# Hybrid decoder step on 8 cores: prompt attention with two heads per step in 64x64 and 128x64 tiles, sample attention in four 32-column tiles, sums of exponentials added on VectorE

**Profiler page.** The page is one execution under the profiler, slowest core; times in us unless marked ns, Lnnn a source line. Parts: engine busy times, 40 slices in busy tenths (PEclk is TensorE's granted clock), DMA queues, the critical chain, the costliest instruction groups (busy, mean ns, idle before and its releaser), DMA issues.

```text
span 559.7 us, 10675 instructions; the slowest of 8 cores (553.6 to 559.7 us)
## 1 busy us (share of the span) xinstructions
PE 535.4 (96%) x4222; PEld 518.8 (93%) x4222; DVE 351.3 (63%) x698; ACT 285.4 (51%) x605; POOL 115.6 (21%) x164
## 2 busy tenths in 40 slices
PE   4989999999899999999999999999999999999983
PEld 4989999999658899999999999999999999999982
DVE  0057885535551223389988857658537999885664
ACT  1134322134325466558878764611055888875452
POOL 4007888037500001520000001210043000001111
PEclk9989999999999999999999999999999999999997
DMA  8797012013440032767777765689885888884851
GB/s 258 232 326 256 27 54 79 2 26 95 127 181 1 2 116 111 234 220 263 266 264 263 259 238 215 228 310 310 275 286 213 301 279 276 276 286 166 189 192 42
DMA packets 17939, 108.39 MB, mean 194 GB/s; under 512 B 2716, under 2 KB 4108, under 8 KB 5728
## 3 DMA queue, kind: packets, MB, share of 16 engines
q1 hardware_dynamic: 16576, 104.60, 55.7%
q0 software_dynamic: 1312, 3.09, 2.1%
HBM read 106.19 MB, written 1.50 MB: 192 GB/s over the span
## 4 chain that ended last, share of the span: by engine, by line
PE 84%; DMA 6%; DVE 5%; issue 1%; POOL 1%; ACT 1%; SPq 0%; POOLq 0%; ACTq 0%; DVEq 0%
PE PS L661 28%; PE PS L646 15%; PE PS L662 11%; DMA RINGW<-in_w_stream 6%; PE PS L675 6%; PE PS L674 6%; PE PS L676 6%; PE PS L839 4%; PE PS L827 3%; DVE Z L1436 1%; DVE RINGL L1177 1%; DVE MX L1328 1%; PE PS L831 1%; POOL SUMS L601 1%; PE PS L799 1%
## 5 line engine op out<-in xcount | busy, mean ns | idle before, releaser
L1177 DVE TENSOR_TENSOR RINGL<-RINGW,WHI 128x1024 fp32r<-128x1024 f32 x122 | 148.2, 1227 | 33.0 <-ACT WHI L1085 33.0
L661 PE MATMUL PS<-X,WHI 128*128 128x302 f32 (+1 forms) x640 | 156.7, 339 | 0.1
L662 PE MATMUL PS<-X,RINGL 128*128 128x152 f32 (+1 forms) x640 | 147.6, 231 | 0.0
L1085 ACT CAST WHI<-RINGW 128x1024 fp32r<-128x1024 f32 x124 | 127.9, 1045 | 5.3 <-DMA RINGW<-in_w_stream 5.3
L662 PEld LDWEIGHTS PS<-X,RINGL 128*128 128x128 f32 x640 | 122.4, 191 | 0.0
L661 PEld LDWEIGHTS PS<-X,WHI 128*128 128x128 f32 x640 | 120.7, 189 | 0.3 <-DVE X L1428 0.2
L661 PE MATMUL PS<-H,WHI 128*128 128x302 f32 (+1 forms) x352 | 86.6, 339 | 1.5 <-DVE RINGL L1177 1.5
L662 PE MATMUL PS<-H,RINGL 128*128 128x152 f32 (+1 forms) x352 | 81.3, 231 | 0.0
L661 PEld LDWEIGHTS PS<-H,WHI 128*128 128x128 f32 x352 | 66.4, 189 | 1.9 <-DVE RINGL L1177 1.9
L662 PEld LDWEIGHTS PS<-H,RINGL 128*128 128x128 f32 x352 | 67.4, 191 | 0.0
L1071 ACT ACTIVATE PT<-PS,NEGC 128x143 f32<-128x143 f32 x72 | 27.2, 380 | 31.6 <-PE PS L831 30.6
(11 more groups left out here) (261 smaller groups left out, 1056.7 us busy)
## 6 DMA issues: line engine op xcount, KB each, us to landing
RINGW<-in_w_stream SPq DMA_DIRECT2D x88, 1024.0 KB, 6.1
XCARAW<-in_x_keys SPq DMA_DIRECT2D x2, 1064.0 KB, 9.6
XCBRAW<-in_x_keys SPq DMA_DIRECT2D x2, 1064.0 KB, 7.5
WKRAW<-in_w_k SPq DMA_DIRECT2D x2, 1024.0 KB, 17.1
WVRAW<-in_w_v SPq DMA_DIRECT2D x1, 1040.0 KB, 10.8
WVRAW<-in_w_v SPq DMA_DIRECT2D x2, 520.0 KB, 13.5
RINGW<-in_w_stream SPq DMA_DIRECT2D x2, 512.0 KB, 8.0
CST<-in_consts SPq DMA_DIRECT2D x1, 1019.5 KB, 10.9
```

The costliest lines, as they stand in the source:

```text
L661: pe.matmul(PS[:, bank(g), 0:2 * n], WHI[:, no % HRING, i % HTL, :], x[:, k, 0:2 * n], start=k == 0, stop=False)
L662: m = pe.matmul(PS[:, bank(g), 0:n + n % 2], low_place(i // PT_)[:, i % PT_, :], x[:, k, 0:n + n % 2], start=False, stop=k == last)
L1085: act.copy(WHI[:, SPLIT_NO[hf] % HRING], raw_half(place, hf)).then_inc(w_hi, 1)
L1177: return dve.tensor_tensor(out, raw, hi.bitcast(F32), ALU.subtract)
```

**Old kernel.**

- time, median of 3 runs (lowest to highest): 562.71 us (562.02 to 567.37)
- profiled execution: its own time: 561.64 us
- profiled execution: span of the slowest core (all cores): 559.7 us (553.6 to 559.7)
- TensorE matmul busy: 535.4 us (96%)
- VectorE busy: 351.3 us (63%)
- ScalarE busy: 285.4 us (51%)
- GpSimd busy: 115.6 us (21%)
- share of TensorE in the chain that ended last: 84%
- granted TensorE clock, mean of the cores: 0.991 to 0.996
- stretch 168.0 to 219.8 us, the attention loop: TensorE matmul, weight load, VectorE, ScalarE busy: 51.80, 46.45, 11.90, 29.70 us

**Computes.**

```python
def fox_attend(q, c_q, pos_q, k, v, c_k, pos_k):
    s = jnp.einsum('bqhd,bkhd->bhqk', q, k).astype(jnp.float32) * (HEAD_DIM_B ** -0.5)
    bias = jnp.transpose(c_q, (0, 2, 1))[:, :, :, None] - jnp.transpose(c_k, (0, 2, 1))[:, :, None, :]
    mask = pos_k[None, :] <= pos_q[:, None]
    s = jnp.where(mask[None, None], s + bias, -jnp.inf)
    p = jax.nn.softmax(s, axis=-1)
    return jnp.einsum('bhqk,bkhd->bqhd', p.astype(v.dtype), v)
...
# the sample: 512 cached keys and 8 new ones, 8 queries, 8 heads
att = fox_attend(q, c_all[:, past:], pos_s_q, k_all, v_all, c_all, pos_s_k)
mix_s = jnp.concatenate([conv_out, att.reshape(db, ds, ATT_B_CH)], axis=-1) @ w_out_even[i]
```

**Modification.** The prompt's loop has 36 steps, one for each pair of heads and key block. Scores are four products of 64x64 tiles (two heads by two halves of the keys), values two products of 128x64 tiles, one for each head. The key bias and the maxima come in by one bf16 product for each head, whose left side CBX (the key sums split in three bf16 parts) is made on GpSimd and whose right side RR is made on VectorE. One exp without a bias covers both heads. VectorE adds the exponentials over the 9 key blocks in ESUM, and a product with ones gives the sums once for each pair. The sample's scores and values are taken in four tiles of 32 columns, one for each pair of heads. The transposes of the key sums (`sums_of_keys`) fall away.

Lines that are taken out in longer runs are left out here; they stand in the kernel above.

```diff
-        QBD, o = at("QBD", o, [P, HT, NH * NQ])
+        QBD, o = at("QBD", o, [P, HT, 4 * NQ])
...
-        NEGC, o = at("NEGC", o, [P, NSLOT * NH])
...
+        PT, o = at("PT", z_at + 2 * KT * N0 * 4 + 4 * 192 * 4, [P, 4, 2, PQ])
+        ESUM, o = at("ESUM", o, [P, 2, 2, PQ])
         RC, o = at("RC", o, [P, 2, PQ])
+        PTS, o = at("PTS", o, [P, (NPAGE + 1) * P])
...
+            gp.tensor_copy(RR[0:96], const("nsel", 96).unsqueeze(2).to_broadcast([96, NH, PQ])).then_inc(rr_set, 1)
+            gp.wait_ge(rr_set, 1)
...
+            gp.wait_ge(cnrm_ready, 1)
+            gp.wait_ge(cb_ready, 2)
+            gp.tensor_tensor(CR[:], LFT[:, 0:NKEY], CB[0:NH, 0:NKEY], ALU.subtract).then_inc(cbx_step, 1)
+            gp.tensor_copy(CBX[0:NH, 0:NKEY], CB[0:NH, 0:NKEY]).then_inc(cbx_ready, 1)
+            gp.wait_ge(cbx_step, 3)
+            gp.tensor_copy(CRM[:], CR[:]).then_inc(cbx_step, 1)
+            gp.wait_ge(cbx_step, 4)
+            gp.wait_ge(cbx_ready, 1)
+            gp.tensor_copy(CBX[32:32 + NH, 0:NKEY], CRM[:]).then_inc(cbx_ready, 1)
+            gp.wait_ge(cbx_ready, 2)
+            gp.tensor_tensor(CBX[64:64 + NH, 0:NKEY], CR[:], CRM[:], ALU.subtract).then_inc(cbx_ready, 1)
...
             def sample_scores(u):
-                base, rows = 6, NH * NQ
+                base = 6
                 pe.wait_ge(kp_in, 16 * NPAGE)
                 pe.wait_ge(cs_ready, 2)
-                pe.wait_ge(negc_ready, 1)
                 pe.wait_ge(cmean_ready, 1)
                 pe.wait_ge(cvar_ready, 1)
                 for b, lo, hi in key_parts((NPAGE + 1) * P):
-                    out = PS[0:rows, base + b, 0:hi - lo]
+                    out = PS[:, base + b, 0:hi - lo]
                     for c in range(HT):
                         k = KTP[:, :, c * PAGE:(c + 1) * PAGE] if b == 0 else KTR[:, c, MCOL:NKP]
-                        pe.matmul(out, QBD[:, c, :], k, start=c == 0, stop=False)
+                        pe.matmul(PS[32 * c:32 * (c + 1), base + b, 0:hi - lo], QBD[:, c, :], k, start=True, stop=False)
                     m = pe.matmul(out, const("nbds"), CSP[:, lo:hi], start=False, stop=b == 0)
                     if b == 0:
                         maxima_turned()
                     else:
-                        m = pe.matmul(out, IDN[:, 0:rows], const("ms"), start=False, stop=True)
+                        m = pe.matmul(out, IDN, const("ms"), start=False, stop=True)
                 m.then_inc(mx_done, 1)
...
+            def scores(t):
+                p, s = t // NSLOT, t % NSLOT
+                if t >= 2:
+                    pe.wait_ge(exp_done, t - 1)
+                for e in range(2):
+                    own = slice(HD * e, HD * (e + 1))
+                    for j in range(2):
+                        pe.matmul(PS[HD * j:HD * (j + 1), 2 * (t % 2) + e, 0:PQ], KTR[own, p, s * P + HD * j:s * P + HD * (j + 1)],
+                                  QZ[own, 2 * p + e, 0:PQ], start=True, stop=False)
+            def biases(t):
+                p, s = t // NSLOT, t % NSLOT
                 if s in (0, 1, 8):
...
+                    cols, mask = {0: (PQ, MTB[:, 0:PQ]), 1: (HP, MTB[:, PQ:PQ + HP]), 8: (PQ, MTB[:, PQ + HP:])}[s]
+                    for e in range(2):
+                        pe.matmul(PS[:, 2 * (t % 2) + e, 0:cols], IDB[:], mask, start=False, stop=False)
+                if t in (0, NSLOT):
+                    pe.wait_ge(rr_ready, p + 1)
+                for e in range(2):
+                    m = pe.matmul(PS[:, 2 * (t % 2) + e, 0:PQ], CBX[:, s * P:(s + 1) * P], RR[:, 2 * p + e, :], start=False, stop=True)
+                m.then_inc(st_done, 1)
+            def values(t):
+                p, s = t // NSLOT, t % NSLOT
+                pe.wait_ge(exp_done, t + 1)
+                if s == 0 and p >= 2:
+                    pe.wait_ge(att_ready, p - 1)
+                for e in range(2):
+                    m = pe.matmul(PS[HD * e:HD * (e + 1), 4 + p % 2, 0:PQ], VA[:, s, p, 2 * HD * e:2 * HD * e + HD], PT[:, t % 4, e, :], start=s == 0, stop=s == NSLOT - 1)
                 m.then_inc(pv_done, 1)
+            def totals(p):
+                pe.wait_ge(esum_step, (NSLOT - 1) * (p + 1))
+                for e in range(2):
+                    m = pe.matmul(PS[HD * e:HD * (e + 1), 4 + p % 2, 256:256 + PQ], ONE[:, 0:HD], ESUM[:, p % 2, e, :], start=True, stop=True)
+                m.then_inc(den_done, 1)
             def sample_turned():
-                rows = NH * NQ
                 pe.wait_ge(sexp_done, 1)
                 for g in range(NPAGE + 1):
-                    m = pe.transpose(PS[:, 6, rows * g:rows * (g + 1)], PSP[0:rows, g * P:(g + 1) * P], IDN[0:rows, 0:rows])
+                    m = pe.transpose(PS[:, 6 + g // 4, P * (g % 4):P * (g % 4 + 1)], PSP[:, g * P:(g + 1) * P], IDN)
                 m.then_inc(sst_done, 1)
             def sample_values():
                 pe.wait_ge(pts_ready, 1)
                 pe.wait_ge(vp_in, 16 * NPAGE)
-                rows = NH * NQ
                 for g in range(NPAGE + 1):
...
+                    for c in range(HT):
+                        p = PTS[:, P * g + 32 * c:P * g + 32 * (c + 1)]
+                        v = VP[:, g, c * P:(c + 1) * P] if g < NPAGE else bass.AP(
+                            tensor=VA[:].tensor, offset=VA[:, NSLOT - 1, c, 0:1].offset, ap=[list(VA[:].ap[0]), [2 * HD, 2], [1, HD]])
+                        m = pe.matmul(PS[32 * c:32 * (c + 1), 7, 0:P], p, v, start=g == 0, stop=g == NPAGE)
                 m.then_inc(spv_done, 1)
             def sample_back():
                 pe.wait_ge(om_ready, 1)
...
+                pe.matmul(PS[:, 6, 0:HT * NQ], OM[:], const("selqs"), start=True, stop=True).then_inc(sback_done, 1)
+            scores(0)
+            scores(1)
+            pe.wait_ge(rr_set, 1)
+            pe.wait_ge(cbx_ready, 3)
+            for t_ in range(NSTEP + 2):
+                if t_ < NSTEP:
+                    if t_ >= 2:
+                        scores(t_)
+                    biases(t_)
+                if t_ == 5:
                     sample_turned()
-                if n == 2 * NSLOT:
+                if t_ == NSLOT:
                     sample_values()
-                if n == 4 * NSLOT:
+                if t_ == 2 * NSLOT:
                     sample_back()
-                if n >= 3:
-                    values(n - 3)
+                if t_ >= 2:
+                    values(t_ - 2)
+                if t_ % NSLOT == 2 and t_ > 2:
+                    totals(t_ // NSLOT - 1)
+            totals(HT - 1)
...
+            for n in range(NSTEP):
                 act.wait_ge(st_done, n + 1)
...
+                if n >= 4:
+                    act.wait_ge(pv_done, n - 3)
+                    act.wait_ge(esum_step, added(n - 4))
+                act.activation(PT[:, n % 4], PS[:, 2 * (n % 2):2 * (n % 2) + 2, 0:PQ], ACT.Exp).then_inc(exp_done, 1)
+                if n == 1:
                     act.wait_ge(sneg_ready, 1)
-                    act.activation(PSP[0:rows, :], banks(6, rows, (NPAGE + 1) * P), ACT.Exp, bias=MX[0:rows, NMAX:NMAX + 1]).then_inc(sexp_done, 1)
-            sums(NH - 1)
+                    act.activation(PSP[:], banks(6, P, (NPAGE + 1) * P), ACT.Exp, bias=MX[:, NMAX:NMAX + 1]).then_inc(sexp_done, 1)
...
+            last = slice(96, P)
+            turned = PS[last, 5, 0:PQ]
+            dve.tensor_copy(RH[last, 0, :], turned).then_inc(rt_step, 1)
             dve.wait_ge(rt_step, 1)
...
+            dve.tensor_tensor(RH[last, 1, :], turned, RH[last, 0, :], ALU.subtract).then_inc(rt_step, 1)
+            dve.tensor_scalar(RV[last, 0, :], RH[last, 0, :], const("part")[last, 0:1], None, ALU.mult).then_inc(rt_step, 1)
+            dve.wait_ge(rt_step, 3)
+            dve.scalar_tensor_tensor(RV[last, 1, :], RH[last, 1, :], const("part")[last, 1:2], RV[last, 0, :], ALU.mult, ALU.add).then_inc(rt_step, 1)
+            dve.wait_ge(rt_step, 4)
+            for lo, hi in ((0, 2), (2, NH)):
+                dve.tensor_tensor(RR[last, lo:hi, :], const("nsel")[last, lo:hi].unsqueeze(2).to_broadcast([32, hi - lo, PQ]),
+                                  RV[last, 1:2, :].to_broadcast([32, hi - lo, PQ]), ALU.mult).then_inc(rr_ready, 1)
...
+            dve.tensor_scalar(MX[:, NMAX:NMAX + 1], MX[:, NH + 1:NMAX], -1.0, None, ALU.mult).then_inc(sneg_ready, 1)
+            def attended(p):
+                dve.wait_ge(den_done, p + 1)
+                dve.reciprocal(RC[:, p % 2, :], PS[:, 4 + p % 2, 256:256 + PQ]).then_inc(rc_ready, 1)
+                dve.wait_ge(rc_ready, p + 1)
+                dve.tensor_tensor(MIX0[:, HT + p, 0:PQ], PS[:, 4 + p % 2, 0:PQ], RC[:, p % 2, :], ALU.mult).then_inc(att_ready, 1)
+            for n in range(NSTEP):
+                p, s = n // NSLOT, n % NSLOT
+                dve.wait_ge(exp_done, n + 1)
+                if s:
+                    if s > 1:
+                        dve.wait_ge(esum_step, added(n) - 1)
+                    elif p >= 2:
```

(149 more changed lines are left out.)

40 lines of the change are left out of this document (11 added, 29 removed).

**After the run.** Change in run time: -0.9%.

| | before | after |
|---|---|---|
| time, median of 11 runs each | 564.54 us | 558.98 us |
| ratio | | 0.991, 95% interval 0.989 to 0.994 |
| profiled execution: its own time | 561.64 us | 559.55 us |
| span of the slowest core (all cores) | 559.7 us (553.6 to 559.7) | 557.7 us (541.0 to 557.7) |

What follows compares the result with a forecast made beforehand. TensorE was taken to bound the attention loop. Loop -5.4 us, sample -4 us, additions +3 us and some transposes falling away gave about -7.5 us: 555 us, range 542 to 571 us.

Steps and rivals of the forecast that it cites:

- The step of a pair of heads: Attention loop: 1.05 us for a pair of heads, 36 pairs making 37.8 us in place of 43.2 us, a gain of 5.4 us.
- neighbouring tiles overlap only in part: Loop's narrow tiles: each float32 product is two instructions, one tile's second following its first, so a pair exceeds 0.60 us.
- each change of tile shape costs 0.15 us: Loop on TensorE: three shape changes a step, about 0.15 us each, from a first full tile at 0.44 us, not 0.29.
- The sample: Sample's value products (4.44 us) and scores (3.58 us): about half, 4 us, gained if four tiles overlap.
- The additions: Four products for the sums, about 1.5 us, plus a longer start and longer last sum, about 1.5 us more.
- the transposes that fall away: Some of these transposes counted as further gain in the sum, with no size of their own stated.
- Exp and addition: Beside TensorE in the loop: joint exp about 0.5 us, VectorE addition about 0.45 us, both below the step.
- Nothing else changes: Rest of the kernel: nothing downstream of attention changes; the stretch ahead of attention got no term for gathers or waits.

**Why the prediction came near, and which of its steps failed.**

The time of 558.98 us against 564.54 us before (ratio 0.991, 0.989 to 0.994) is the sum of two opposite effects. Attention became about 12 us shorter on every core, because products in narrow tiles ran side by side. Ahead of it TensorE all but stopped for some 8 us on cores 0 to 3, because two small memsets had been put in front of the gathers of the cached keys and values; these cores reached attention 9 to 13 us late, and they set the time. The forecast was 555 us, a gain of about 7.5 us. It lies near the result by luck: it underrated the gain and didn't see the loss.

**The step of a pair of heads.** For one step of the loop 1.05 us was forecast in place of 2 x 0.60 us; the trace has 1.03 us. The size was right, one of its two reasons was wrong. The forecast said that neighbouring tiles overlap only in part, because each float32 product is two instructions, and that each change of tile shape costs 0.15 us. The tiles overlap in full. The loop's first two groups of scores (L862; L871 are masks, L875 key biases) have no other shape between them, and TensorE's records of core 4 after show them (start us, us):

```profile
161.82 0.72 PE L862 MATMUL PS<-QZ,KTR 64*64 64x143 f32 x16
162.48 0.30 PE L871 MATMUL PS<-MTB,IDB 128*128 128x143 bf16 x2
...
163.55 0.48 PE L862 MATMUL PS<-QZ,KTR 64*64 64x143 f32 x8 [0.32 <-ACT PT L1112]
163.96 0.30 PE L875 MATMUL PS<-RR,CBX 128*128 128x143 bf16 x2
```

One group of four 64x64 tiles takes 163.96 - 163.55 = 0.41 us with its change of shape, two groups 162.48 - 161.82 = 0.66 us. The second adds 0.25 us, what one full tile of 143 columns took before (0.24 us). So 0.24 us of scores, 0.12 us of biases and, if they overlap as the scores do, 0.24 us of values make 0.60 us, and the other 0.43 us of the step are three changes of shape, by estimate 0.14 us each. With the bias products taken in the shape of the values, one change fewer, a step fell from 1.03 to 0.90 us and the loop from 41.9 to 38.5 us, though it had more products. The Trainium skill, TensorEngine Tiling (Array Packing), Key Properties, says that different tiles can run weight loads and products in parallel, and that a change of the tiling mode drains TensorE. This case agrees with both: 0.25 us for four tiles, 0.13 us less for a step with one change fewer.

**The sample.** Half of the time of the sample's products, 4 us, was forecast as gain. Its value products went from 4.44 to 1.23 us and its first score products from 3.58 to 1.00 us, 5.8 us for these two alone. Four 32-column tiles take little over a quarter of the time that the same work took before, so the term was too small.

**The additions.** 3 us were allowed for the four products of the sums, the longer start and the last sum, and about 1 us of gain for the transposes that fall away. With them in, the loop still became 51.0 - 41.9 = 9.1 us shorter, 6.1 us of it in 36 steps (36 x 0.17 us). Exp and addition stayed beside TensorE as forecast, at 410 and 455 ns against 1030 ns for the step. In all, attention became 11.9 us shorter where the forecast had 7.5 us. The steps (6.1 us) and the sample's products (5.8 us) make that sum by themselves, so the additions and the rest cancel.

**Nothing else changes.** The forecast said that nothing downstream changes, and it gave the stretch ahead of attention no term. That term failed, and it decides the result. GpSimd clears a new buffer for the key sums with two memsets (2.2 us) directly ahead of the gathers of the cached keys and values. On cores 0 to 3 TensorE then issues its key products 0.7 to 1.4 us apart while those gathers run, 7 in 8 us where another core issued 67, and goes on at half the clock (0.50) for some 5 us. The row maxima, where attention begins, start at 154 to 158 us there, against 144 to 146 us before. With the two memsets put behind the gathers the changed kernel took 550.6 us, ratio 0.977 (0.975 to 0.979), and the long waits were gone on cores 0 to 3. With the same two memsets put into the kernel before, in front of its gathers, that one took 570.3 us, ratio 1.012 (1.010 to 1.014), with the long waits on cores 4 to 7. The two effects, -2.3% and +1.2%, add to -1.1%, close to the -0.9% measured. So the memsets in front of the gathers are shown to be the cause of the loss.

Not shown is by what path they act. The profile names no releaser for these waits. The start of the gathers on a core doesn't decide alone. The memsets put the first gathers 2.2 us later, but those of the keys by less than 1 us: they start 12.0 to 12.1 us behind the core's first store of v (out_v_own) in both kernels with the memsets in front, on the cores that waited and on those that didn't, against 11.2 to 11.9 us in the kernel before. With the gathers of the values moved away, waits of 1.3 to 2.2 us were left on four cores. Cores 4 to 7 were hit in the kernel before with the memsets, cores 0 to 3 in the changed kernel; why one half and not the other stays open, and the record doesn't say whether these two ran on the same chip.

One path that the traces speak against is a late refill of instructions. The Trainium skill, Runtime: NRT & Kernel Launch, Instruction fetch mechanics, says that an engine's instructions are refilled in blocks of 16 KiB by its own DMA queue. The page of the profile agrees on the size (q8 instruction: 35 packets, 0.57 MB), and by the 256 instructions that the section gives for a block TensorE's 8774 products and weight loads make 34.3 blocks, so q8 is its queue by estimate. On core 0 after, these are the queues at work from 132 to 142.5 us and then from 142.5 to 143 us (packets, MB, share of 16 engines; q0 carries the gathers):

```profile
q0 software_dynamic: 602, 1.94, 69.9%
...
q8 instruction: 1, 0.02, 12.0%
```

The next block moves only after the products are back at their quick pace (142.01 us). On core 4, which didn't wait, it moves between 135 and 136 us. So no landing of a block ended the wait, and the late block looks like a consequence of it.

**What to carry to other kernels.**

Four narrow products side by side cost TensorE no more here than one full tile (0.25 us), so count the changes of shape in a step too: about 0.14 us each, and giving neighbouring products one shape was worth 3.4 us of the loop. When a change adds small work to an idle engine, look at what that engine launches next: 2.2 us of memsets on GpSimd cost 7 to 8 us of the kernel's time where they stood in front of gathers, though TensorE's waits name neither. Compare all cores, not only the slowest: the gain of 12 us in attention stood on all of them, and reached the end on cores 4 to 7, while the time showed less than half of it.

**What the runs showed of the hardware that was not expected.**

- While gathers by GpSimd ran, TensorE's issue slowed with no releaser in the profile: products came 0.7 to 1.4 us apart instead of 0.12 us, for some 8 us, in each of two kernels on the four cores of one half.
- Within that stretch of few products the granted clock fell, and in the 4.5 us behind it it stood at 0.50, with the key products 0.22 us apart instead of 0.12 us.
- Four float32 products in 64x64 tiles took 0.25 us behind others of the same shape, as one full tile did, and 20 products of 128 columns in four 32-column tiles 1.23 us in all.
